# Forty unread split-form products in ten reading orders behind the last product

## The diff under test

Behind the last call of `ple`, TensorE's program gets ten groups of four products. All have the same stationary operand, 128 columns of `n_hi`, and write the same 288 columns of bank 3 of `px`, which nothing reads afterwards. `n_hi` holds the fp32r high part of the normalised activations, KT rows of 288 elements in each partition, contiguous. The groups differ in the order in which the 288 moving columns are read: contiguous; runs of 2, 4, 8 and 16 taken in turn from two halves; runs of 32 from three thirds; contiguous from element 16 on; and 32, 16 or 144 elements read over and over, 9, 18 or 2 times.

```diff
             for j in range(2):
                 ple(N_OUT // 2 - 1, j, at_end=j == 1)
 
+            flat_n = n_hi[:, 0:4, :].rearrange("p a t -> p (a t)")
+            own = flat_n[:, 0:T]
+            orders = [own]
+            for run in (2, 4, 8, 16):
+                orders.append(own.rearrange("p (z c u) -> p c z u", z=2, u=run))
+            orders.append(own.rearrange("p (z c u) -> p c z u", z=3, u=32))
+            orders.append(flat_n[:, 16:16 + T])
+            orders.append(flat_n[:, 0:32].unsqueeze(1).broadcast_to([P, 9, 32]))
+            orders.append(flat_n[:, 0:16].unsqueeze(1).broadcast_to([P, 18, 16]))
+            orders.append(flat_n[:, 0:144].unsqueeze(1).broadcast_to([P, 2, 144]))
+            for moving in orders:
+                for _ in range(4):
+                    M(px[:, 3, 0:T], n_hi[:, 4, 0:P], moving, start=True, stop=True)
```

## The program it belongs to

```python
h = h + jnp.concatenate([o_a, o_b, o_c], axis=-1) @ lw['w_out']
n2 = rmsnorm(h, lw['g_ffn'])
h = h + (jax.nn.silu(n2 @ lw['w_ffn_gate']) * (n2 @ lw['w_ffn_up'])) @ lw['w_ffn_down']
gate = jax.nn.sigmoid(rmsnorm(h, lw['g_ple']) @ lw['w_ple_gate'])
h = h + gate * (p_l @ lw['w_ple_proj'])
```

## Where the time went without the edit

| what | value |
| --- | --- |
| device time, median of 3 | 1392.62 us |
| profiled execution, its own time | 1392.5 us |
| its span in the trace | 1390.7 us |
| TensorE matmul, busy | 1386.6 us, 10751 instructions |
| TensorE weight load, busy | 1374.7 us |
| VectorE, ScalarE, GpSimd, busy | 858.5, 583.1, 130.5 us |
| granted TensorE clock, mean | 1.00 |

### Profiler output for the unedited kernel

How to read it: one execution, slowest core, us unless ns; L and a number is a source line. 1 busy time by engine, 2 the same in 40 slices (tenths; PEclk the granted TensorE clock), 3 DMA queues, 4 the chain that set the end, 5 groups by cost and what they waited for, 6 DMA issues and landing times.

```text
span 1390.7 us, 28673 instructions
## 1 busy us (share of the span) xinstructions
PE 1386.6 (100%) x10751; PEld 1374.7 (99%) x10751; DVE 858.5 (62%) x1180; ACT 583.1 (42%) x706; POOL 130.5 (9%) x218
## 2 busy tenths in 40 slices
PE   9999999999999999999999999999999999999999
PEld 9999999999999999999999999999999999999999
DVE  7778877758876555555544445555555556667554
ACT  7456744665334333333333333333333333335332
POOL 1522113101221000000000000000000001111000
PEclk9999999999999999999999999999999999999999
DMA  9757445446555545455545556555454545556553
GB/s 305 194 192 232 143 140 178 141 143 232 181 168 162 170 154 170 159 167 165 165 143 163 164 165 192 165 165 166 155 173 155 167 133 164 161 162 196 185 158 116
DMA packets 77256, 236.76 MB, mean 170 GB/s; under 512 B 14408, under 2 KB 14944, under 8 KB 76952
## 3 DMA queue, kind: packets, MB, share of 16 engines
q1 hardware_dynamic: 72072, 223.23, 50.6%
q0 software_dynamic: 4096, 11.58, 2.9%
q10 hardware_dynamic: 1040, 1.28, 0.3%
HBM read 231.21 MB, written 4.47 MB: 169 GB/s over the span
## 4 chain that ended last, share of the span: by engine, by line
PE 100%; DVE 0%; ACT 0%; issue 0%; POOL 0%; DVEq 0%; POOLq 0%
PE acc L510 32%; PE acc L512 31%; PE acc L511 31%; PE px L1563 0%; PE px L1621 0%; PE px L1680 0%; PE px L1513 0%; PE px L1523 0%; PE px L1520 0%; PE px L1526 0%; PE px L510 0%; PE px L512 0%; PE px L511 0%; PE px L1742 0%; PE px L1633 0%; PE px L1724 0%
## 5 line engine op out<-in xcount | busy, mean ns | idle before, releaser
L462 DVE TENSOR_TENSOR w_lo<-w_raw,w_hi 128x1024 fp32r<-128x1024 f32 (+3 forms) x446 | 509.7, 1148 | 317.0 <-ACT w_hi L456 308.3
L456 ACT ACTIVATE w_hi<-w_raw 128x1024 fp32r<-128x1024 f32 (+3 forms) x446 | 439.3, 988 | 551.8 <-PE acc L512 539.8
L510 PE MATMUL acc<-n_hi,w_hi 128*128 128x288 f32 x1664 | 492.5, 296 | 0.0
L511 PE MATMUL acc<-n_lo,w_hi 128*128 128x288 f32 x1664 | 490.9, 295 | 0.0
L512 PE MATMUL acc<-n_hi,w_lo 128*128 128x288 f32 x1664 | 489.2, 294 | 0.0
L512 PEld LDWEIGHTS acc<-n_hi,w_lo 128*128 128x128 f32 x1664 | 313.4, 188 | 0.0
L511 PEld LDWEIGHTS acc<-n_lo,w_hi 128*128 128x128 f32 x1664 | 312.2, 188 | 0.0
L510 PEld LDWEIGHTS acc<-n_hi,w_hi 128*128 128x128 f32 x1664 | 311.6, 187 | 0.0
L510 PE MATMUL acc<-x_hi,w_hi 128*128 128x288 f32 x816 | 244.7, 300 | 0.0
L511 PE MATMUL acc<-x_lo,w_hi 128*128 128x288 f32 x816 | 240.8, 295 | 0.0
L512 PE MATMUL acc<-x_hi,w_lo 128*128 128x288 f32 x816 | 240.0, 294 | 0.0
(11 more groups left out here) (297 smaller groups left out, 888.3 us busy)
## 6 DMA issues: line engine op xcount, KB each, us to landing
w_raw<-in_w_gu SPq DMA_DIRECT2D x176, 512.0 KB, 3.9
w_raw<-in_w_in SPq DMA_DIRECT2D x76, 512.0 KB, 4.3
w_raw<-in_w_down SPq DMA_DIRECT2D x64, 384.0 KB, 3.1
w_raw<-in_w_down SPq DMA_DIRECT2D x64, 320.0 KB, 3.0
w_raw<-in_w_ple SPq DMA_DIRECT2D x32, 576.0 KB, 3.7
w_raw<-in_w_out SPq DMA_DIRECT2D x32, 512.0 KB, 4.2
w_raw<-in_w_in SPq DMA_DIRECT2D x12, 256.0 KB, 5.6
proj<-in_xT SPq DMA_DIRECT2D x8, 288.0 KB, 6.2
```

The costliest lines, as they stand in the source:

```text
L456: nc.scalar.activation(whi[:, slot, 0:kt * P], raw[:, slot, 0:kt * P], ACT.Copy).then_inc(S("w_hi_done"), 1)
L462: nc.vector.tensor_tensor(wlo[:, slot, 0:kt * P], raw[:, slot, 0:kt * P], whi[:, slot, 0:kt * P].bitcast(F32), ALU.subtract).then_inc(S("w ...
L510: nc.tensor.matmul(out, w_h, row_of(m_hi_, k0 + k), start=first and k == 0, stop=False)
L511: nc.tensor.matmul(out, w_h, row_of(m_lo_, k0 + k), start=False, stop=False)
```

## On the chip

New time over old: 1.0023, so close to no change.

The changed kernel took 1395.99 us (median of 12 runs, 1395.39 to 1396.98), the kernel before beside it 1392.8 us (12 runs, 1392.35 to 1393.35). The ratio is 1.0023, with a 95% interval of 1.0015 to 1.003: 3.19 us slower. The profiled execution took 1396.04 us and its span is 1394.3 us.

A forecast was written before the change was run, and what follows sets the result against it. The prediction took the kernel's end to be bound by TensorE. It added 2.7 us (2.3 us past the old end, 0.4 us exit) and 0.4 us for short runs to 1392.6 us, giving 1395.7 us, range 1394.8 to 1398.0 us.

The forecast's parts named there:

- The overhang: At the kernel's end, 40 added TensorE products take 5.3 us; some 2.3 us stick out past the old end of 1390.7 us.
- the exit of the block: After TensorE's last product, the block's exit must follow TensorE; 0.4 us added.
- The way to a time within 0.2%: Every order streams at full pace and the block's exit hides behind the last product: 1394.9 us; within 0.2% had chance 0.33.
- The allowance for short runs: In the added TensorE stream, 0.4 us for the shortest runs; runs of 2 alone at half pace would add 0.5 us.
- The worst case of the range: In the added TensorE stream, all five rearranged orders at half pace add 2.7 us, giving 1398.0 us.

## Looking back

### Why the prediction was right

The main cause: TensorE now finishes behind the store that used to end the kernel. The prediction gave 1395.7 us. The changed kernel is 3.19 us slower than before (1395.99 against 1392.8 us), and the wait for TensorE at the block's exit grew by 2.9 us, from 0.2 to 3.1 us, with the wait for the store unchanged at 1.2 us. Slower by over 0.2%, to which the prediction gave 0.65, is what the medians show (a ratio of 1.0023), but not beyond the noise: the interval begins at 1.0015.

- **The overhang was the right sum.** The prediction let the 40 products start 0.11 us behind the last old one and run at 0.133 us each beside the tail of VectorE work and store, and counted only what sticks out, 2.3 us, which with 0.4 us for the exit of the block made 2.7 us. With 40 contiguous products in place of the ten orders the kernel was 2.74 us slower than before. That it fits within 0.04 us is partly luck: in the trace the tail, from the start of the last old product to the end of the span, grew by 2.56 us, from 3.22 to 5.78 us. With 16 of them it showed no measurable difference (ratio 1.0001, 0.9991 to 1.001), with 80 it was 7.89 us slower: part of the stream is hidden, and behind that each product costs 0.13 us in full.
- **The exit does follow TensorE.** The way to a time within 0.2% was that every order streams at full pace and the exit hides behind the last product, 1394.9 us. In the changed kernel's trace the stream ends at 1388.24 + 5.79 = 1394.03 us and the span at 1394.3 us, so about 0.25 us of exit follow; the prediction had added 0.4 us.
- **The allowance for short runs had nearly the right size by luck, from a wrong guess of its parts.** No row before the change priced the orders; 0.4 us were allowed, with half pace for runs of 2 as an example (0.5 us for four products). The stream in ten orders lasts 0.32 us longer than the contiguous one. Runs of 2 taken from two halves went at 0.19 us, 0.06 us above contiguous, so their four products make about 0.2 us of it; what is left is spread over the other orders (runs of 4 from two halves took 0.14 us). The worst case of the range, all five rearranged orders at half pace (2.7 us), did not come. The Trainium skill's Advanced Engine Details and Errata, section Memory Cachelines, has full performance in SBUF from two hits on a line of 16 bytes on. The runs here do not agree: every second fp32 element, two to such a line, took 0.256 us a product against 0.132 us contiguous.
- **What the prediction didn't name.** In the profiled execution of the changed kernel the whole stream was 0.65 us late ahead of the change, from the first 9 us on, where ScalarE waits 0.92 us for a weight's load. With 16 products added, the profiled execution was late as well, at a time of 1393.07 us, which is inside the spread of the unchanged kernel's own runs (1392.35 to 1393.38 us over all of them). The one profiled execution of the unchanged kernel was an early one: its span is 1390.7 us, and 19 other runs have a median span of 1391.1 us. If each kernel's tail is the same in all its runs, its median span less the tail of its trace gives the typical start of the last old product, an estimate: 1387.9 us before, 1388.0, 1388.0 and 1387.8 us with 16, 40 and 80 contiguous products, 1388.1 us with the change. That doesn't grow with the products, so the lateness is taken for scatter of the start; that none of it comes with the change is not shown. Of the 3.19 us between the medians 2.95 lie in the tail (6.17 against 3.22 us), and the 0.24 us left over are no more than this scatter.

### What to carry to other kernels

Price work that is added to an engine's end against the tail that is there anyway: from that engine's last start to the end of the span. Here 3.2 us of tail swallowed 16 products whole, while of 40 contiguous ones, 5.5 us, about half stuck out; the wait at the block's exit names which engine was last. The order in which a product's moving columns are read costs little at runs of four 4-byte elements that begin at a multiple of four (0.134 and 0.14 us a product against 0.132 us contiguous), and up to twice the time below that, so a rearranged view is to be looked at for its innermost run.

### What the runs showed of the hardware beyond this

- Moving columns of 4-byte elements, 288 a product: 0.132 us contiguous and 0.134 us for 4 of every 8, but 0.256 to 0.26 us for 2 of every 8, 2 of every 4, every second and every fourth element, at a granted clock of 1.00 throughout. In the orders tried the pace halves and goes no lower.
- Runs of 2 from two places 144 elements apart, in turn, are faster (0.19 us) than runs of 2 going forward in steps of 4 or 8 elements (0.26 us). The cause is open.
- Forty products that reload one stationary operand keep the pace of the main stream, whose operand changes with two of every three products: 0.132 against 0.133 us.
